# Writing out the unit and lap loops of a two-layer trunk kernel, and gathering expert rows straight from the routing's indices

### Which function is being tuned?

```python
def peer_ffn(x, w_pq, sub_keys, u_emb, v_emb):
    q = (xt @ w_pq).reshape(t, PEER_HEADS, 2, PEER_HALF)
    sc = jnp.einsum('thpd,hpnd->thpn', q, sub_keys).astype(jnp.float32)
    s1, i1 = lax.top_k(sc[:, :, 0], PEER_TOPK)
    s2, i2 = lax.top_k(sc[:, :, 1], PEER_TOPK)
    cand = (s1[..., :, None] + s2[..., None, :]).reshape(t, PEER_HEADS, PEER_TOPK * PEER_TOPK)
    top_s, top_i = lax.top_k(cand, PEER_TOPK)
    ...
    experts = (e1 * PEER_KEYS + e2).reshape(t, PEER_HEADS * PEER_TOPK)      # 8 heads x 16 = 128 slots
    gates = jax.nn.softmax(top_s, axis=-1).reshape(t, PEER_HEADS * PEER_TOPK)
    def block(args):                                                       # 128 tokens
        xb, eb, gb = args
        a = jnp.einsum('tkd,td->tk', u_emb[eb], xb).astype(jnp.float32)
        act = (jax.nn.gelu(a) * gb).astype(xb.dtype)
        return jnp.einsum('tk,tkd->td', act, v_emb[eb])

def reference(...):
    for l in range(DEPTH):                                                 # 2 layers
        ...                                                                # hn = rmsnorm(x), four mixers
        x = x + mix @ w_out[l]
        x = x + peer_ffn(rmsnorm(x, norm2_g[l]), p_w_q[l], p_sub_keys[l], p_u[l], p_v[l])
    return x
```

### Which lines change?

The two hardware loops of `interleave`, and SyncE's loop over the weights, become Python loops, so that all eight units and all laps are written out with constants. GpSimd's copy of each four indices into `idxb`, and its wait for the copy, go away: the gather takes its index column from `eidx`, and VectorE no longer waits for those copies before it writes `eidx` again.

```diff
-        idxb = sb("idxb", [P, 2 * RING], I32)
...
-        idx_ready = sem("idx_ready")
...
-            with eng.Fori(1, UNITS) as u:
+            for u in range(1, UNITS):
                 for group, gap in enumerate(mine):
                     for piece, late in gap:
                         piece(u)
...
-            with eng.Fori(FIRST_LAPS, LAPS) as j:
+            for j in range(FIRST_LAPS, LAPS):
                 for q in range(PER_LAP):
                     turn(UNITS - 1, j, q)
...
-                with sp.Fori(layer * BLOCKS + 1, (layer + 1) * BLOCKS) as u:
+                for u in range(layer * BLOCKS + 1, (layer + 1) * BLOCKS):
                     load_weights(u)
...
             def turn(u, j, q):
-                at = j * 2 * RING + q * GROUP
-                nc.gpsimd.tensor_copy(idxb[:, q * GROUP:(q + 1) * GROUP],
-                                      eidx[:, ds(at, GROUP)]).then_inc(idx_ready, 1)
-                pool.wait_ge(idx_ready, nth(u, SLOTS // GROUP, j * PER_LAP + q + 1))
                 for i in range(q * GROUP, (q + 1) * GROUP):
-                    s = i % RING
+                    s, n = i % RING, j * 2 * RING + i
                     pool.wait_ge(row_used, nth(u, SLOTS, j * 2 * RING + i + 1))
                     pool.sem_inc(pool_gate, 1)
                     nc.gpsimd.indirect_dma_start(
                         out=ring[:, s * 2 * D:(s + 1) * 2 * D], out_offset=None, in_=uv[:, :],
-                        in_offset=bass.IndirectOffsetOnAxis(ap=idxb[:, i:i + 1], axis=0),
+                        in_offset=bass.IndirectOffsetOnAxis(ap=eidx[:, n:n + 1], axis=0),
                     ).then_inc(row_in[s], 16)
...
             def indices_out(u, g):
-                if u is not 0:
-                    dve.wait_ge(idx_ready, nth(u - 1, SLOTS // GROUP, ROUTED[g][1] * TOPK // GROUP))
-                    hold()
                 V_.tensor_copy(of_routed(eidx, g, TOPK), of_routed(e1, g, TOPK)).then_inc(eidx_ready, 1)
```

### What does the profiler show before the change?

One profiled execution on the slowest core, in us unless ns is written; L12 is line 12 of the kernel. 1 busy time (PEld: TensorE's weight loads), 2 busy tenths in 40 slices (PEclk: granted clock), 3 DMA queues, 4 the chain that ended last, 5 costly groups with the idle time before them and its releaser, 6 DMA issues.

```text
span 3207.7 us, 36569 instructions
## 1 busy us (share of the span) xinstructions
PE 2677.0 (83%) x9136; PEld 1463.4 (46%) x9136; DVE 2226.8 (69%) x5841; ACT 1249.6 (39%) x3748; POOL 1317.4 (41%) x1327
## 2 busy tenths in 40 slices
PE   6669898798978989689886899879988798987777
PEld 5545454454534545245453554435544454542222
DVE  6498755978469765697658875589756877577444
ACT  3034434344333533335333353334433354333333
POOL 1034444344433444234443344434444344434665
PEclk9779999899989999899998999989999899988999
DMA  6289999899989999999998999989999899999998
GB/s 237 77 323 406 396 410 387 338 410 396 421 358 366 414 392 407 378 385 408 398 421 332 385 391 417 417 322 409 403 421 386 339 419 397 419 359 375 421 422 371
DMA packets 170342, 1213.64 MB, mean 378 GB/s; under 512 B 20592, under 2 KB 20592, under 8 KB 24688
## 3 DMA queue, kind: packets, MB, share of 16 engines
q0 software_dynamic: 147456, 1073.81, 82.8%
q1 hardware_dynamic: 22640, 137.15, 10.5%
HBM read 1208.78 MB, written 2.10 MB: 377 GB/s over the span
## 4 chain that ended last, share of the span: by engine, by line
PE 44%; DVE 27%; DMA 11%; issue 10%; ACT 4%; POOL 3%; DVEq 0%; POOLq 0%; ACTq 0%; SPq 0%
PE acc L986 30%; DMA ring<-uv,idxb 10%; DVE ring L1494 7%; PE ps L782 5%; PE ps L790 4%; DVE arena L1401 3%; POOL ring L536 3%; DVE arena L1394 2%; ACT diag L736 2%; DVE big L1407 2%; DVE mix L1316 1%; DVE big L1456 1%; DVE arena L1458 1%; DVE big L1454 1%; PE ps L871 1%
## 5 line engine op out<-in xcount | busy, mean ns | idle before, releaser
L986 PE MATMUL acc<-ring,diag 128*128 128x512 f32 x4096 | 1965.8, 632 | 372.9 <-ACT diag L736 372.6
L536 POOL DMA_INDIRECT ring<-uv,idxb x1024 | 1226.1, 1197 | 1660.9 <-PE acc L986 1437.6
L1494 DVE CUSTOM_DVE_ANT_0 ring<-xp,ring 128x1024 f32<-128x1024 f32 x1024 | 1221.0, 1223 | 650.3 <-DMA ring<-uv,idxb 636.2
L986 PEld LDWEIGHTS acc<-ring,diag 128*128 128x128 f32 x4096 | 798.8, 201 | 1440.4 <-issue 853.4
L728 ACT ACTIVATE gel<-dots 128x1 f32<-128x1 f32 x1024 | 205.1, 200 | 992.8 <-DVE dots L1494 959.7
L736 ACT ACTIVATE diag<-ident,acts 128x128 f32<-128x128 f32 x1024 | 411.5, 402 | 142.0 <-PE acc L986 33.3
L730 ACT ACTIVATE acts<-gel,gates 128x1 f32<-128x1 f32 x1024 | 301.8, 295 | 43.0
L782 PE MATMUL ps<-wr,xT 128*128 128x256 f32 (+3 forms) x1536 | 297.2, 348 | 11.1 <-ACT xT L577 6.4
L782 PEld LDWEIGHTS ps<-wr,xT 128*128 128x128 f32 x1536 | 258.6, 192 | 62.7 <-issue 31.2
L528 POOL COPY idxb<-eidx 128x4 int32<-128x4 int32 (+1 forms) x256 | 82.9, 324 | 206.9 <-DVE eidx L1483 162.1
L790 PEld LDWEIGHTS ps<-xT,wr 128*128 128x128 f32 x1280 | 151.5, 196 | 23.9 <-issue 14.1
(11 more groups left out here) (255 smaller groups left out, 1440.2 us busy)
## 6 DMA issues: line engine op xcount, KB each, us to landing
wr<-w_all SPq DMA_DIRECT2D x96, 1024.0 KB, 9.1
ring<-uv,idxb POOLq DMA_INDIRECT x1024, 11.5
wr<-w_all SPq DMA_DIRECT2D x8, 1056.0 KB, 12.4
wr<-w_all SPq DMA_DIRECT2D x16, 512.0 KB, 7.8
wr<-w_all SPq DMA_DIRECT2D x8, 640.0 KB, 8.1
kept<-w_all SPq DMA_DIRECT2D x4, 1024.0 KB, 27.7
pmat<-mats SPq DMA_DIRECT2D x2, 1408.0 KB, 15.5
prow<-rows SPq DMA_DIRECT2D x2, 1252.0 KB, 11.8
```

The lines of the kernel that those rows point to most:

```text
L536: nc.gpsimd.indirect_dma_start(out=ring[:, s * 2 * D:(s + 1) * 2 * D], out_offset=None, in_=uv[:, :], in_offset=bass.IndirectOffsetOnAxis( ...
L986: last = T.matmul(acc[:, n * 512:(n + 1) * 512], diag[:, d * P:(d + 1) * P], ring[:, a:a + 512], start=False, stop=False, skip_group_check ...
L1494: V_.tensor_tensor_reduce(out=u_row, in0=xp[:, :], in1=u_row, scale=1.0, scalar=0.0, op0=ALU.mult, op1=ALU.add, accum_out=dots[:, s:s + 1] ...
```

### What were the times without the change?

| what | value |
|---|---|
| median of 3 runs | 3202.19 us |
| the profiled execution's own time | 3209.45 us |
| its span | 3207.7 us, 36569 instructions |
| TensorE busy | 2677.0 us (83%) |
| VectorE busy | 2226.8 us (69%) |
| ScalarE busy | 1249.6 us (39%) |
| GpSimd busy | 1317.4 us (41%) |
| expert rows by DMA (q0) | 1073.81 MB, 82.8% of the 16 DMA engines' span |
| weights and the rest (q1) | 137.15 MB, 10.5% |
| instruction queues (q8, q14) | 246 packets, 2.68 MB, 0.3% |
| chain that ended last | PE 44%, DVE 27%, DMA 11%, issue 10%, ACT 4%, POOL 3% |

### What happened to the run time?

Faster: a run takes 1.6% less time than it did.

The changed kernel takes 3148.01 us (median of 4 runs, 3145.45 to 3151.83) against 3199.43 us before: a ratio of 0.9836, 95% interval 0.9811 to 0.9862. That is 51.4 us less, inside the forecast range of 3125 to 3184 us, and 12 us beyond the forecast of 3160 us. The profiled execution took 3151.83 us, with a span of 3150.1 us (3207.7 before).

The account below looks back on a forecast made before the run. Away from the joints DMA engines bound the kernel; at six joints the gain lies between 34 us (chain's gap) and 62 us (all DMA loss). About 7 us a joint, 42 us, gives 3202 - 42 = 3160 us, range 3125 to 3184.

Parts of the forecast that it names:

- the kernel is bound by DMA away from the joints, and gains nothing there: Just before a joint between units the DMA engines are full, at 418 GB/s; what the change removes there buys little.
- GpSimd's index copies and the counts in registers: Away from the joints: copies sit where GpSimd would wait for a free ring buffer anyway; the same holds for the counts.
- The last laps: The laps at the end, whose loop also goes, should not move.
- the gaps are the jump and the fetch behind it: At six returns to the loop's top engines idle for jump and fetch; the chain's gap is 5.7 us each time.
- GpSimd's gap delays the first gathers of a unit, 3.9 us a joint: At a joint, GpSimd's gap drops the DMA share to 0.22 for 5 us, 3.9 us lost.
- VectorE's gap delays the freeing of buffers: Some 20 us after VectorE's gap at a joint, the DMA share is 0.68 over 20 us, 6.4 us lost.
- A part of the loss: Part of the second DMA loss stays: TensorE must clear the accumulator after VectorE's addition; routing still precedes the dot products.
- the forecast's own upper bound: At the most, all DMA time lost around the joints is gained: 6 x (3.9 + 6.4) = 62 us.
- The rival, that straight code would stall at many more places behind full DMA engines: Instruction fetches stall engines a few us at many places, ending about 3225 us; chance of slower by over 0.5%: 0.04.

### Why was the prediction right on the whole, and wrong in one step?

The main cause is VectorE's jump back to the top of its unit loop. In the kernel before, VectorE stood idle for 5.41 to 5.96 us behind each of six such jumps, 34.0 us in all, while ScalarE's last piece of the unit had ended 0.1 us before the jump and nothing else held VectorE up. With only VectorE's loop written out the kernel took 3152.4 us, and with everything written out but VectorE's loop 3195.4 us, between 3148.0 us for the whole change and about 3200 us before.

**That the kernel is bound by DMA away from the joints, and gains nothing there: right.** It was said that GpSimd's index copies and the counts in registers were off the path. With all loops written out and the copies kept the kernel took 3150.9 us, and with the six jumps gone but all counts still in registers 3151.8 us, where the change itself took 3148.0 us; that is one time within the noise. The last laps were expected not to move, and didn't: from VectorE's first work of the last pass to the start of its last addition it is 711.3 us before and 711.6 us after. There the loop jumps back too, but VectorE's idle time is 0.13 to 0.15 us. A rival was in the change besides: it also dropped 13 of ScalarE's 114 table loads, 16.7 us. They are not the gain: with VectorE's loop alone written out all 114 are there and the gain is whole, and with VectorE's loop alone kept they are gone and the gain is too.

**That the gaps are the jump and the fetch behind it: right.** One loop of the same engine shows 5.4 to 6.0 us behind a jump over 1002 instructions and 0.13 to 0.15 us behind a jump over 37, and the jump's own record lasts under 0.1 us in both. The fetch shows in the trace of the kernel in which only VectorE's unit loop was left. In each of its six gaps an 8 KB packet of the instruction queue lands 3.9 to 4.8 us after the jump, and VectorE goes on 1.46 to 1.60 us after that; the later the packet, the longer the gap (5.44 to 6.28 us). In the kernel before, the short loop's stretch from 3000 us to the end has no instruction packet at all. The Trainium skill, Runtime: NRT & Kernel Launch, section Instruction fetch mechanics, says that most engines hold two blocks of 256 instructions, read ahead only in sequence, and have to fetch by DMA where a taken branch leaves that window. The trace agrees: loops of 1002, 628 and 455 instructions stall and loops of 37 to 86 don't. 455 is under two full blocks, so it would also matter how much of the two blocks lies behind the jump, and no run here shows that.

**That GpSimd's gap delays the first gathers of a unit, 3.9 us a joint: wrong.** This is the step that failed. The gap was real, 5.1 to 5.6 us, but GpSimd then had to wait for a ring buffer in any case: in the second pass its first gather started 4.61 us after the first matmul of the last rows before, and 4.60 us after. With only GpSimd's loop written out the kernel took 3196.6 us (ratio 0.9984, 0.9970 to 0.9998), not the 3177 us of that term. The hole in the DMA was read as GpSimd's because its "issue" gap lay beside it; it belongs to the buffers, which all wait for the same late group of rows, and it is partly still there (a DMA share of 0.46, from 0.22).

**That VectorE's gap delays the freeing of buffers: right, and undersized.** In the 20 us behind VectorE's first work of the second pass, TensorE did 28 matmuls at a granted clock of 0.66 and the DMA engines stood at 0.70. After the change it was 52 matmuls at 0.91, and 1.00. The loss was put at 6.4 us a joint. Measured in the 32 us from VectorE's first work of a pass, the DMA engines lost 40.7 us over the six joints before and 7.8 us after. A part of the loss was expected to stay, for clearing the accumulator and the routing; these 7.8 us, 1.3 us a joint, are what did. So 33 of the 51.4 us are seen there, and the whole gain, 8.6 us a joint, hangs on VectorE's loop by the two runs above.

**The number was in part luck.** The forecast took 7 us a joint out of 3.9 for GpSimd and 6.4 for VectorE. Without the term that failed, the forecast's own upper bound would have been 6 x 6.4 = 38 us, under the 51.4 us measured; a term that isn't there covered part of what the other lacked.

**Where the size comes from, and what stays open.** With no jump, but VectorE held back by 5.55 us of added sums at each joint, the kernel took 27.3 us more than the change, for 33 us of delay; with twice the pause 60.1 us more, for 65 us. The DMA engines' loss in the same 32 us windows rises by 30.3 and 64.4 us, so lateness alone accounts for what the pauses cost. VectorE's loop, with all else written out, held its first work back by 6.1 us a joint, 36 us in all, and the loss in these windows rises by 36.4 us; but the kernel took 46.3 us more. At the pauses' rate of 0.82 to 0.92 the delay makes 30 to 34 us. Counting VectorE's registers at the 3.0 us that they added beside the pause, which is within the noise, some 9 to 13 us, about a quarter, are the loop's in a way that these runs don't tell, and they don't lie in the 32 us behind the joints. The intervals of these times are 3 to 8 us to either side, so the rest is not a sharp number. TensorE's clock may have a part in it: its lower level (1.2 GHz) was granted for 363 us after the change, 403 us with the single pause, and 420 us with VectorE's loop. But with the doubled pause it was 421 us, and there the cost stayed under the delay.

**The rival, that straight code would stall at many more places behind full DMA engines: not seen.** Written out, VectorE has no idle time over 1.2 us in the units that isn't a wait for a semaphore, and the instructions fetched fell from 2.68 MB to 2.02 MB.

### What carries over to other kernels?

A hardware loop whose body is many hundred instructions long cost VectorE, ScalarE and GpSimd some 4 to 6 us each at each turn here (455 to 1002 instructions), and a short one (37 to 86) 0.11 to 0.15 us; nothing between was measured. Write out the long one, keep the short one. What it is worth is set by one engine alone, the one whose first work behind the turn ends the chain; write that engine's loop out first and measure, since it may bring all (here 51.0 of 51.4 us). A gap of "issue" beside a hole in the DMA isn't yet its cause: look whether the engine, once it is back, goes on at once or waits again for something else. And a forecast with two terms that comes out right isn't yet two right terms: each needs a run of its own.

### What did the runs show of the hardware that was not expected?

The jump is dear only when it goes far: 5.4 to 6.0 us over 1002 instructions of VectorE against 0.13 to 0.15 us over 37. The dear one waits for instructions: in all six gaps of the kernel that kept only VectorE's unit loop, an 8 KB packet of the instruction queue landed 1.46 to 1.60 us before VectorE went on. The Trainium skill, Advanced Engine Details and Errata, section Control Flow Timing, puts a compare-and-branch at about 108 ns. In VectorE's trace one that isn't taken comes to that, with 60 ns of record and 50 ns of idle time, and a short jump back to 0.19 to 0.21 us; the far jump's 5.4 to 6.0 us are of another kind. Arithmetic in registers for every count, some 1482 such records on VectorE alone in the kernel before, cost nothing that could be measured. And writing VectorE's loop out made the program fetch fewer instructions, 25 packets of 8 KB for its six jumps back.
